# Encoder layer on eight cores: the last matrix product in three banks, cut last weight loads, gain ahead of the last norm, merged output stores

**Trace summary.** How to read it: one execution, slowest core, us unless ns; L and a number is a source line. 1 busy time by engine, 2 the same in 40 slices (tenths; PEclk the granted TensorE clock), 3 DMA queues, 4 the chain that set the end, 5 groups by cost and what they waited for, 6 DMA issues and landing times.

```text
span 618.8 us, 4974 instructions; the slowest of 8 cores (613.4 to 618.8 us)
## 1 busy us (share of the span) xinstructions
PE 477.2 (77%) x2038; PEld 191.2 (31%) x2038; DVE 91.3 (15%) x192; ACT 91.1 (15%) x219; POOL 17.9 (3%) x26
## 2 busy tenths in 40 slices
PE   7989999999999999766675865665566667667653
PEld 3555647685443333211121211121111112112111
DVE  2332337852501000000000000000000000001002
ACT  2433626642400110000010000010000001001002
POOL 0200011120000000000000000000000000000001
PEclk9999888889998989999999799999999999999997
DMA  7799999999999999999999999999999999999992
GB/s 222 253 320 340 351 343 288 351 310 287 334 341 345 348 348 316 346 347 344 350 337 311 352 346 343 354 333 329 348 345 348 345 327 340 343 349 346 343 313 61
DMA packets 31906, 201.08 MB, mean 325 GB/s; under 512 B 4242, under 2 KB 4952, under 8 KB 8332
## 3 DMA queue, kind: packets, MB, share of 16 engines
q1 hardware_dynamic: 31580, 200.42, 95.8%
q10 hardware_dynamic: 304, 0.35, 0.2%
HBM read 200.22 MB, written 0.54 MB: 324 GB/s over the span
## 4 chain that ended last, share of the span: by engine, by line
DMA 61%; PE 30%; SPq 3%; DVE 3%; issue 1%; ACT 1%; POOL 0%; POOLq 0%; DVEq 0%; ACTq 0%
DMA raw<-in_weights 40%; DMA raw_late<-in_weights 16%; PE bank L443 15%; DMA raw_last<-in_weights 5%; PE bank L471 3%; PE bank L474 3%; PE bank L477 3%; SPq L358 2%; PE bank L614 1%; SPq L327 1%; PE bank L455 1%; PE bank L587 1%; PE bank L686 1%; PE bank L481 1%; PE bank L482 1%
## 5 line engine op out<-in xcount | busy, mean ns | idle before, releaser
L443 PE MATMUL bank<-raw,act_a 128*64 128x512 f32 x432 | 104.2, 610 | 45.6 <-DMA raw<-in_weights 45.0
L443 PE MATMUL bank<-raw,act_b 128*64 128x512 f32 x424 | 102.6, 612 | 30.4 <-DMA raw<-in_weights 29.6
L443 PEld LDWEIGHTS bank<-raw,act_a 128*64 128x64 f32 x432 | 27.6, 137 | 119.7 <-DMA raw<-in_weights 75.7
L443 PEld LDWEIGHTS bank<-raw,act_b 128*64 128x64 f32 x424 | 27.7, 138 | 98.1 <-issue 53.4
L443 PE MATMUL bank<-raw_late,act_a 128*64 128x512 f32 x152 | 37.1, 609 | 16.8 <-DMA raw_late<-in_weights 16.8
L443 PE MATMUL bank<-raw_late,act_b 128*64 128x512 f32 x152 | 38.7, 636 | 14.5 <-DMA raw_late<-in_weights 14.3
L1190 DVE TENSOR_SCALAR y<-bank,rstd 128x512 f32<-128x512 f32 x4 | 3.0, 750 | 283.8 <-PE bank L443 283.8
L940 ACT ACTIVATE y<-bank,rstd 128x512 f32<-128x512 f32 x4 | 2.7, 687 | 285.4 <-PE bank L443 285.4
L471 PE MATMUL bank<-w_hi,xs 128*128 128x512 f32 x96 | 31.5, 438 | 2.9 <-ACT w_hi L752 2.0
L443 PE MATMUL bank<-raw,xt 128*64 128x512 f32 x128 | 31.3, 640 | 0.3 <-DMA raw<-in_weights 0.3
L474 PE MATMUL bank<-w_lo,xs 128*128 128x512 f32 x96 | 28.9, 412 | 1.0 <-DVE w_lo L991 1.0
(11 more groups left out here) (165 smaller groups left out, 309.0 us busy)
## 6 DMA issues: line engine op xcount, KB each, us to landing
raw<-in_weights SPq DMA_DIRECT2D x130, 1024.0 KB, 32.3
raw_late<-in_weights SPq DMA_DIRECT2D x38, 1024.0 KB, 32.9
raw_last<-in_weights SPq DMA_DIRECT2D x16, 1024.0 KB, 33.1
raw<-in_x SPq DMA_DIRECT2D x4, 1024.0 KB, 14.7
raw<-in_weights SPq DMA_DIRECT2D x4, 256.0 KB, 8.9
raw_late<-in_weights SPq DMA_DIRECT2D x4, 256.0 KB, 27.9
bias<-bias_scratch SPq DMA_DIRECT2D x4, 160.0 KB, 23.6
out<-y ACTq DMA_DIRECT2D x2, 128.0 KB, 2.7
```

What stands on the lines that cost most here:

```text
L443: last = pe.matmul(bank[rows(b // 2), banks[b % 2], :], act, raw_of(u)[:, cols(b)], start=start, stop=stop)
```

**Timings so far.**

| | us |
|---|---|
| median of 3 runs | 620.51 |
| lowest and highest | 619.88, 620.93 |
| the profiled execution's own time | 620.64 |
| its span on the slowest core | 618.8 |
| spans of the eight cores | 613.4 to 618.8 |
| PE busy on the slowest core | 477.2 (77%) |
| DMA in the chain that ended last | 61% of the span |
| PE in the same chain | 30% of the span |

**Reference program.**

```python
def rmsnorm(x, g):
    xf = x.astype(jnp.float32)
    y = xf * lax.rsqrt(jnp.mean(xf * xf, axis=-1, keepdims=True) + EPS)
    return (y * g.astype(jnp.float32)).astype(x.dtype)
...
        m = rmsnorm(h, mlp_norm_g[i])
        h = h + jnp.square(jax.nn.relu(m @ w_up[i])) @ w_down[i]
        e = rmsnorm(p[i] @ ple_w[i], ple_norm_g[i])
        gate = jax.nn.sigmoid(rmsnorm(h, gate_norm_g[i]) @ w_gate[i])
        h = h + gate * e
    return rmsnorm(h, final_norm_g)
```

**Patch.** The gate's product goes into three banks instead of two: 512, 256 and 256 columns of each half. Of the last two units, the first 768 columns of each half are loaded first (two loads), then the other 256 (two loads), and TensorE takes them in that order. Sigmoid, product and addition run on the three parts. The last norm's squares are scaled by the root of 1/2048 when they are taken, so that only the epsilon is added to the sum. The gain is multiplied into y by VectorE for all columns ahead of the reciprocal root; before, GpSimd did so for one half of the columns and the last VectorE operation did it for the other. Each of the two queues stores its 512 columns of both halves in one transfer instead of two.

```diff
+GATE_COLS, B_GATE = ((0, COLS), (COLS, 3 * COLS // 2), (3 * COLS // 2, FOLD)), (6, 7, 3)
...
+        def out_columns(half):
+            return bass.AP(tensor=out.tensor, offset=half * COLS, ap=[[FOLD, 2], [D, TOK], [1, COLS]])
... SyncE
-            for u in range(1, UNITS - 1):
+            for u in range(1, UNITS - 2):
                 load(u)
...
-            sp.wait_ge(*used(BEFORE[UNITS - 1][1]))
-            for b in (0, 2, 1, 3):
-                sp.dma_start(raw_of(UNITS - 1)[:, cols(b)], weights[UNITS - 1, :, cols(b)]).then_inc(last_in[b], 16)
+            def load_columns(u, first, end, done):
+                from_, to = (t.rearrange("p (s c) -> p s c", s=2)[:, :, first:end] for t in (weights[u], raw_of(u)))
+                sp.dma_start(to, from_).then_inc(done, 16)
+
+            cut = GATE_COLS[2][0]
+            for n, u in enumerate((UNITS - 2, UNITS - 1)):
+                sp.wait_ge(*used(BEFORE[u][1]))
+                load_columns(u, 0, cut, last_in[n])
+            for n, u in enumerate((UNITS - 2, UNITS - 1)):
+                load_columns(u, cut, FOLD, last_in[2 + n])
             sp.wait_ge(out_dve, 1)
-            for s in range(2):
-                sp.dma_start(out[:, s * FOLD:s * FOLD + COLS], gate[rows(s), 0:COLS]).then_inc(stored, 16)
-            sp.wait_ge(stored, 64)
+            sp.dma_start(out_columns(0), y[:, 0:COLS]).then_inc(stored, 16)
+            sp.wait_ge(stored, 32)
... GpSimd
-            pool.wait_ge(h_added, 6)
-            pool.wait_ge(gain_wide, 4)
-            pool.tensor_tensor(y[:, COLS:FOLD], h[:, COLS:FOLD], final_gain[:, COLS:FOLD], ALU.mult).then_inc(f_gained, 1)
             folded_rstd(N_FINAL)
... TensorE
+            def gate_part(k, c, start, stop):
+                first, end = GATE_COLS[c]
+                for s in range(2):
+                    last = pe.matmul(bank[rows(s), B_GATE[c], 0:end - first], act_a[:, k, :],
+                                     raw_of(U_GATE + k)[:, s * FOLD + first:s * FOLD + end], start=start, stop=stop)
+                return last
+
-            for k in range(KT - 1):
+            for k in range(KT - 2):
                 if k % (FB // 2) == 0:
                     pe.wait_ge(m_ready, 3 + (k >= FB // 2))
-                unit(U_GATE + k, B_UP, act_a[:, k, :], k == 0, False)
+                pe.wait_ge(slot_in[SLOT[U_GATE + k]], FILL[U_GATE + k])
+                for c in range(3):
+                    last = gate_part(k, c, k == 0, False)
+                last.then_inc(unit_used, 1)
...
-            for b in (0, 2, 1, 3):
-                pe.wait_ge(last_in[b], 16)
-                last = pe.matmul(bank[rows(b // 2), B_UP[b % 2], :], act_a[:, KT - 1, :], raw_of(UNITS - 1)[:, cols(b)], start=False, stop=True)
-                if b >= 2:
-                    last.then_inc(gate_mm, 1)
+            pe.wait_ge(last_in[0], 16)
+            for c in range(2):
+                gate_part(KT - 2, c, False, False)
+            pe.wait_ge(last_in[1], 16)
+            for c in range(2):
+                gate_part(KT - 1, c, False, True).then_inc(gate_mm, 1)
+            pe.wait_ge(last_in[2], 16)
+            gate_part(KT - 2, 2, False, False)
+            pe.wait_ge(last_in[3], 16)
+            gate_part(KT - 1, 2, False, True).then_inc(gate_mm, 1)
             norm_sum(N_FINAL, 5)
... ScalarE
+            for c, (first, end) in enumerate(GATE_COLS):
+                act.wait_ge(gate_mm, c + 1)
+                act.activation(gate[:, first:end], bank[:, B_GATE[c], 0:end - first], ACT.Sigmoid,
+                               scale=rstd[:, N_GATE:N_GATE + 1]).then_inc(sig_done, 1)
             for b in range(2):
-                act.wait_ge(gate_mm, b + 1)
-                act.activation(gate[:, cols(b)], bank[:, B_UP[b], :], ACT.Sigmoid, scale=rstd[:, N_GATE:N_GATE + 1]).then_inc(sig_done, 1)
-            for b in range(2):
-                act.wait_ge(h_added, 4 + b + 1)
-                act.activation(junk[:, cols(b)], h[:, cols(b)], ACT.Square, accum_out=sumsq[:, N_FINAL, b:b + 1]).then_inc(h_squared, 1)
+                act.wait_ge(h_added, 4 + (1, 3)[b])
+                act.activation(junk[:, cols(b)], h[:, cols(b)], ACT.Square, scale=D ** -0.5,
+                               accum_out=sumsq[:, N_FINAL, b:b + 1]).then_inc(h_squared, 1)
+            act.wait_ge(f_gained, 2)
             act.wait_ge(norm_ready, N_FINAL + 1)
-            act.wait_ge(f_gained, 1)
             act.activation(y[:, COLS:FOLD], y[:, COLS:FOLD], ACT.Copy, scale=rstd[:, N_FINAL:N_FINAL + 1]).then_inc(out_act, 1)
             act.wait_ge(out_act, 1)
-            for s in range(2):
-                act.dma_start(out[:, s * FOLD + COLS:(s + 1) * FOLD], y[rows(s), COLS:FOLD]).then_inc(stored, 16)
+            act.dma_start(out_columns(1), y[:, COLS:FOLD]).then_inc(stored, 16)
... VectorE
+            for c, (first, end) in enumerate(GATE_COLS):
+                dve.wait_ge(sig_done, c + 1)
+                dve.tensor_tensor(gate[:, first:end], gate[:, first:end], e[:, first:end], ALU.mult).then_inc(gated, 1)
+                dve.wait_ge(gated, c + 1)
+                dve.tensor_tensor(h[:, first:end], h[:, first:end], gate[:, first:end], ALU.add).then_inc(h_added, 1)
+            dve.wait_ge(gain_wide, 4)
             for b in range(2):
-                dve.wait_ge(sig_done, b + 1)
-                dve.tensor_tensor(gate[:, cols(b)], gate[:, cols(b)], e[:, cols(b)], ALU.mult).then_inc(gated, 1)
-                dve.wait_ge(gated, b + 1)
-                dve.tensor_tensor(h[:, cols(b)], h[:, cols(b)], gate[:, cols(b)], ALU.add).then_inc(h_added, 1)
-            folded_mean(N_FINAL)
-            dve.wait_ge(gain_wide, 4)
+                dve.wait_ge(h_added, 4 + (1, 3)[b])
+                dve.tensor_tensor(y[:, cols(b)], h[:, cols(b)], final_gain[:, cols(b)], ALU.mult).then_inc(f_gained, 1)
+            dve.wait_ge(norm_mm, N_FINAL + 1)
+            dve.tensor_scalar(ms[:, N_FINAL:N_FINAL + 1], bank[:, B_NORM, 0:1], EPS, None, ALU.add).then_inc(norm_mean, 1)
+            dve.wait_ge(f_gained, 1)
             dve.wait_ge(norm_ready, N_FINAL + 1)
-            dve.scalar_tensor_tensor(gate[:, 0:COLS], h[:, 0:COLS], rstd[:, N_FINAL:N_FINAL + 1], final_gain[:, 0:COLS],
-                                     op0=ALU.mult, op1=ALU.mult).then_inc(out_dve, 1)
+            dve.tensor_scalar(y[:, 0:COLS], y[:, 0:COLS], rstd[:, N_FINAL:N_FINAL + 1], None, ALU.mult).then_inc(out_dve, 1)
```

**Outcome.** New time over old: 1.0137, so slower.

| | before | changed |
|---|---|---|
| median, us | 620.72 (4 runs) | 630.02 (4 runs) |
| lowest and highest, us | 619.88, 622.71 | 629.30, 630.74 |
| profiled execution: span of the slowest core, us | 618.8 | 628.9 |
| spans of the eight cores, us | 613.4 to 618.8 | 622.4 to 628.9 |

The ratio of times is 1.0137, with a 95% interval of 1.0118 to 1.0156. The forecast of 619.2 us, between 617.6 and 620.9, missed in size and in sign.

A forecast was written before the change was run, and what follows sets the result against it. The weight stream was taken to bound the kernel until about 604.6 us, leaving a tail of some 14 us to change. Gains of 0.6 + 0.1 + 0.5 = 1.2 to 1.3 us gave 620.51 - 1.3 = 619.2 us, between 617.6 and 620.9.

The forecast's parts named there:

- The stores: Output stores at the end: of the two that a queue issues in 1.26 us, one goes, worth 0.3 to 0.6 us.
- The way to a slower kernel: Weight loads: pieces of 1 and 3 KB run slower, last slab lands after 608.5, about 621.9 us; chance of slower 0.12.
- TensorE: Start of the tail: 768-column slab lands up to about 0.5 us earlier, first sigmoid comes 0.5 to 1.1 us earlier.
- VectorE's six operations instead of four: Chain from the first product to h: two operations of about 0.69 us and four of 0.4, 3.0 instead of 2.8 us.
- From the last squares to the scaled output: Path to the reciprocal root gets no shorter; the last VectorE operation loses an operand, bringing perhaps 0.1 us.

**Why the prediction was wrong.**

The main cause. I forecast 619.2 us, and the changed kernel took 630.02 where the one before took 620.72. The change merged the two output stores of each queue into one whose access pattern in memory is 2 x 64 x 512, the two halves of the columns outside. Such stores are served by two of the sixteen DMA engines, the same two for both queues: while they run the DMA share is 0.13 and 51 GB/s flow, so that 0.52 MB take about 10.3 us, at the very end, where nothing overlaps them. The core ended 13.3 us after the first issue where it had ended 4.3 us after it. With the stores alone put back the kernel took 620.47 us against 621.13 before (ratio 0.9995, 0.9967 to 1.0022); with the merge alone put into the kernel before it took 630.02 (ratio 1.0115). Neither the number of transfers nor their size is the cause: two stores per queue whose slowest dimension was still 2 took 631.27 us, one store per queue of the same 256 KB with 128 rows outside took 619.25. With 4 outside, the share was 0.26 and the core ended 9.3 us after the issue. The small packets under 512 B tell the same: 16 for each store with 64 or 128 rows outside, 4 with 4, 2 with 2. By the rule of the Trainium skill (page "DMA: Bandwidth & Descriptors", section "Why a DMA increments its semaphore by 16 and not by 1": the largest k up to 16 that divides both slowest dimensions), k would be 2, 4 and 16 here. The shares of 0.13 and 0.26, and the 0.84 of the store with 128 rows outside, agree.

Point by point:

- The stores (the step that failed). I counted the issue only: two stores issued in 1.26 us, one goes, 0.3 to 0.6 us gained. The issue did shrink, to 0.60 us, a gain of 0.66. The transfer behind it stood in the sum at nothing, as if unchanged, without a look at it. With rows of one half it kept all engines busy for some 2.3 us; merged it kept two busy for some 11. I never compared the shape of the new access pattern with that of the old.
- The way to a slower kernel. I gave a slower kernel a chance of 0.12, and the strongest way that I named was the cut weight loads in pieces of 3 and 1 KB, with 621.9 us. That is not what happened: with those loads in place and the stores put back the kernel was not slower. TensorE did wait 0.21 us for the last slab, but the third bank's sigmoid ended at 611.15 and VectorE came to that part only at 611.88, so this cost nothing. The danger was in the other transfer that the diff reshapes.
- TensorE. I expected the first sigmoid 2.35 us after TensorE starts on the first slab of 768 columns, and so 0.5 to 1.1 us earlier than before. The first such slab did start as soon as the unit before it was done (605.81), but the sigmoid came 609.03 - 605.81 = 3.22 us after that, and 3.1 to 4.0 us on the eight cores: TensorE waited 0.50 us for the second large slab (0.4 to 1.2 on the eight), where before it had not waited between the last two units. Why that slab came late was not tested. From the start of the third-last unit to the first sigmoid the slowest cores show 5.16 instead of 5.39 us, but the eight cores spread from 5.3 to 7.1 before and from 5.1 to 6.6 after, with a median of 5.4 and 5.8. No gain can be read from that.
- VectorE's six operations instead of four. Expected cost 0.2 us; from the first sigmoid to the last squares it went from 611.01 - 607.51 = 3.50 to 612.79 - 609.03 = 3.76 us, and so on every core: 0.26. This estimate held.
- From the last squares to the scaled output. Expected no gain but 0.1 us. It reads 613.66 - 611.01 = 2.65 before and 615.09 - 612.79 = 2.30 after. But TensorE's norm sum took 1.02 us in the one, at a granted clock of 0.50, and 0.61 in the other, at 0.95; before the change core 7, with 0.61, had 607.87 - 605.63 = 2.24 us. At like clock nothing is gained: the multiplications by the gain were not in the path before either (GpSimd's 1.26 us ended before the root was begun), and VectorE's are not now (they end at 613.96, the norm sum at 614.18). The last VectorE operation went from 0.75 to 0.49 us, 0.26 instead of the 0.1 expected, and with it SyncE's store starts as much earlier; ScalarE's 0.72 beside it still sets the second store.

So the last VectorE operation gives back what the six operations cost: at like clock the time from the first sigmoid to the first store issue was 6.59 us before and 6.59 us after. A compute part that sums to about zero fits the interval of the run with the stores put back, -2.0 to +1.4 us. Whether it gives a few tenths of a microsecond is open; the runs cannot resolve it. There is something to gain in the stores, though: a single store per queue with 128 rows outside ended the core 3.16 us after its issue, where two stores with 64 rows took 4.36. Its rows lay in another order than the one wanted, and no single store with the right order was tried that is as wide.

**What to carry to other kernels.**

When a diff changes the access pattern of a transfer, read the outermost dimension of both sides before anything else: two transfers with 2 outside ran at 51 GB/s together, two of the same bytes with 128 outside at 315. Cutting such a transfer in two, or issuing from two queues, didn't help, as all of them ran on the same two engines. Fewer transfers save issue time (0.66 us here), but that is a gain only if the merged pattern still has a large outermost dimension: 64 and 128 were wide here, 2 and 4 were not. In a profile, a DMA share that stands at a small constant (0.13, 0.26) while a transfer is in flight tells how many of the sixteen engines it has, and here the number of packets under 512 B for each store told the same. The time from the last issue to the end of the span is the first thing to compare where a kernel ends in a store.

**What the runs showed of the hardware.**

The issue time of a store did not follow its bytes: 256 KB as 2 x 64 x 512 took 0.60 us to issue, one of 128 KB with 64 rows about 0.6 (1.26 for two), and 256 KB as 128 x 512 0.35 us. What in the pattern sets it was not tested. Two engines moved 1 KB pieces nearly as fast as 2 KB pieces (48 against 51 GB/s on the plateau). With four engines, on another chip, the rate was 67 and 88 GB/s in two stretches of 2 us, below twice that of two, though the share doubled. Narrow stores from two queues did not spread: two merged stores, or four of half their size, still gave a share of 0.13 to 0.14.
